# Down projection and final norm of a decoder layer, token-major instead of feature-major

### What is the reference?

```python
def rms_norm(x, gain):
    xf = x.astype(jnp.float32)
    y = xf * lax.rsqrt(jnp.mean(xf * xf, axis=-1, keepdims=True) + EPS)
    return (y * gain.astype(jnp.float32)).astype(x.dtype)

def hybrid_layer(...):
    ...
    x = x + rms_norm(merged @ w_out, norm_mix_post)
    h = rms_norm(x, norm_ffn_pre)
    f = (jax.nn.silu(h @ w_ffn_gate) * (h @ w_ffn_up)) @ w_ffn_down
    return x + rms_norm(f, norm_ffn_post)
```

### What does the change do?

The columns of the down weights are put in another order, so that the first two chunks hold the even feature tiles and the last two the odd ones. Chunk `i` of the four is no longer folded: ScalarE copies one half of the bank (64 partitions) to the other partitions' rows, VectorE adds the other half from PSUM into `y_tok`, ScalarE squares that with a sum along the row, and VectorE multiplies by the gain. Tokens stay on partitions, so the norm is one number for each partition. The last pass is one multiply-and-add instruction for each of three column ranges, all on VectorE, each followed by its store. In the middle of the feed-forward TensorE turns the residual `x2` to the same layout and spreads the gain row over the partitions; ScalarE copies both from PSUM. The row is a new load of 8 KB. A Sqrt on a constant is added ahead of the last eviction. The piece before the last is loaded in tiles too.

```diff
@@ -250,7 +250,7 @@
 
 LOADS = [("h", 0), ("x", 0), ("x", 1), ("h", 1), ("x", 2), ("x", 3)] + own_units(0, PIECES)
 
-TILEWISE = (("h", 0), ("x", 0), ("p", PIECES - 1))
+TILEWISE = (("h", 0), ("x", 0), ("p", PIECES - 2), ("p", PIECES - 1))
 
 
 def slot_of(load):
@@ -315,7 +315,15 @@
     return SCAN_AT.get(s)
 
 
-OUT_PARTS = (slice(0, 6), slice(6, 11), slice(11, KT))
+OUT_PARTS = (slice(0, 448), slice(448, 768), slice(768, 1024))
+TURN_X2_AT = tuple(AT["p", M_FFN + 40 + 2 * r] for r in range(3))
+
+
+def down_part(n):
+
+    i = n - C_DOWN
+    rows, other = slice(OWN * (i // 2), OWN * (i // 2) + OWN), slice(OWN - OWN * (i // 2), P - OWN * (i // 2))
+    return i, rows, other, slice(512 * (i % 2), 512 * (i % 2) + 512)
 
 
 def build(nc, A, out):
@@ -401,6 +409,15 @@
         x2 = at_kb("x2", 148, [P, KT, OWN])
         xg = at_kb("xg", 189.5, [P, KT, OWN])
         og2 = at_kb("og2", 160, [P, KT, OWN])
+        gain_row = at_kb("gain_row", 181.5, [1, D])
+        gain_tok = at_kb("gain_tok", 136, [P, 1024])
+        o_tok = at_kb("o_tok", 140, [P, 1024])
+        y_tok = at_kb("y_tok", 144, [P, 1024])
+        yg_tok = at_kb("yg_tok", 148, [P, 1024])
+        x2_tok = at_kb("x2_tok", 152, [P, 1024])
+        y_sq = at_kb("y_sq", 201.5, [P, 512])
+        sums = at_kb("sums", 205.375, [P, 2])
+        rs_tok = at_kb("rs_tok", 205.4375, [P, 1])
         f_st = at_kb("f_st", 164, [P, FF // P, OWN])
         act_t = at_kb("act_t", 201.5, [P, 2, 4 * OWN])
         mul_t = at_kb("mul_t", 199.5, [P, 2, 4 * OWN])
...
...
@@ -562,9 +582,12 @@
                 if load == ("p", M_OUT + 6):
                     sp.wait_ge(y_made, 1)
                     sp.dma_start(x_own[:], A["x_own"]).then_inc(own_in, 16)
-            for kts, made in zip(OUT_PARTS, ((out_made, 1), (out_made, 2), (out_pool, 1))):
-                sp.wait_ge(*made)
-                sp.dma_start(out[:, kts, :], og[:, kts, :]).then_inc(stored, 16)
+                if load == ("p", M_FFN + 20):
+                    sp.wait_ge(merged, 8)
+                    sp.dma_start(gain_row[:], A["gain_row"]).then_inc(row_in, 16)
+            for i, cols in enumerate(OUT_PARTS):
+                sp.wait_ge(out_made, i + 1)
+                sp.dma_start(out[:, cols], o_tok[:, cols]).then_inc(stored, 16)
             sp.wait_ge(stored, 16 * len(OUT_PARTS))
 
         @block.tensor
@@ -615,6 +638,8 @@
                 _, n, j = STREAM[m]
                 if j == 0 and n >= 2:
                     pe.wait_ge(ev_done, n - 1)
+                if j == 0 and n >= C_DOWN + 2:
+                    pe.wait_ge(y_added, n - C_DOWN - 1)
                 if n < C_VO:
                     pe.wait_ge(dil_made, j + 1)
                 elif n == C_VO:
@@ -837,6 +862,33 @@
                     mm = nc.tensor.matmul(ps[:, 6, 0:OWN], ones[:, :], sq[:, kt, :], start=kt == 0, stop=kt == KT - 1)
                 mm.then_inc(r2_bc, 1)
 
+            def turn_x2(r):
+
+                if r:
+                    pe.wait_ge(kept_x2, r)
+                else:
+                    pe.wait_ge(x2_made, 1)
+                if r == 0:
+                    for k in range(8):
+                        mm = nc.tensor.transpose(ps[:, 2 + k // 4, P * (k % 4):P * (k % 4) + P],
+                                                 x2[:, 2 * k:2 * k + 2, :].rearrange("p k n -> p (k n)"), ident[:, :])
+                else:
+                    pe.wait_ge(row_in, 16)
+                    rows = slice(OWN * (r - 1), OWN * r)
+                    for c in range(2):
+                        at = 1024 * (r - 1) + 512 * c
+                        mm = nc.tensor.matmul(ps[rows, 2 + c, :], ones[0:1, 0:OWN], gain_row[0:1, at:at + 512],
+                                              start=True, stop=True)
+                mm.then_inc(turned_x2, 1)
+
+            def token_square_sums():
+
+                for c in range(2):
+                    pe.wait_ge(y_squared, 3 + c)
+                    for rows in (slice(0, OWN), slice(OWN, P)):
+                        mm = nc.tensor.matmul(ps[rows, 7, 0:1], fold[:, :], sums[:, c:c + 1], start=c == 0, stop=c == 1)
+                mm.then_inc(y_summed, 1)
+
             ffn = AT["p", M_FFN]
             for s, unit in enumerate(UNITS):
                 if s == SOFTMAX:
@@ -861,14 +913,15 @@
                     ssm_outputs()
                 if s == ffn + 3:
                     ffn_norm_sums()
+                if s in TURN_X2_AT:
+                    turn_x2(TURN_X2_AT.index(s))
                 n = ended_at(s - 1)
-                if n is not None and s != ffn:
+                if n is not None and s != ffn and n < C_DOWN:
                     fold_chunk(n)
                 n = ended_at(s - 3)
-                if n is not None and (C_OUT <= n < C_FFN - 1 or n >= C_DOWN):
-                    sum_squares(n - C_OUT if n < C_FFN else 4 + n - C_DOWN)
-            fold_chunk(CHUNKS - 1)
-            sum_squares(7)
+                if n is not None and C_OUT <= n < C_FFN - 1:
+                    sum_squares(n - C_OUT)
+            token_square_sums()
 
         @block.scalar
         def _(act):
@@ -890,6 +943,15 @@
             def evict(n):
 
                 act.wait_ge(piece_done, own_up_to(last_piece(n)))
+                if n >= C_DOWN:
+                    i, rows, other, _ = down_part(n)
+                    if i >= 2:
+                        act.wait_ge(y_added, i - 1)
+                    else:
+                        act.wait_ge(fold_done, n - 2)
+                    nc.scalar.activation(ev[rows, (n - 1) % 2, :], ps[other, 4 + n % 2, :], ACT.Copy
+                                         ).then_inc(ev_done, 1)
+                    return
                 if n == C_V1:
                     dst = v1[:, :]
                 else:
@@ -923,11 +985,16 @@
                     if i >= 2:
                         act.wait_ge(merged, i - 1)
                     nc.scalar.activation(act_t[:, i % 2, :], t_bank(n), ACT.Sigmoid).then_inc(t_used[n % 2], 1)
-                elif C_OUT <= n < C_FFN or n >= C_DOWN:
+                elif n >= C_DOWN:
+                    i, rows, _, cols = down_part(n)
+                    act.wait_ge(y_added, i + 1)
+                    if i == 0:
+                        act.wait_ge(f_made, FFC)
+                    nc.scalar.activation(y_sq[rows, :], y_tok[rows, cols], ACT.Square,
+                                         accum_out=sums[rows, i % 2:i % 2 + 1]).then_inc(y_squared, 1)
+                elif C_OUT <= n < C_FFN:
                     act.wait_ge(fold_done, folds_after(n))
-                    i = n - C_OUT if n < C_FFN else n - C_DOWN
-                    if n == C_DOWN:
-                        act.wait_ge(r2_bc, 1)
+                    i = n - C_OUT
                     nc.scalar.activation(sq[:, 4 * i:4 * i + 4, :], tiles(t_bank(n)), ACT.Square).then_inc(squared, 1)
                 elif C_FFN <= n < C_DOWN and (n - C_FFN) % 2 == 0:
                     i = (n - C_FFN) // 2
@@ -997,8 +1064,15 @@
                         ACT.Copy, scale=gains[:, 0, kt:kt + 1])
                 ins.then_inc(px_ev, 1)
 
-            def root(count):
-                act.wait_ge(n_var, count)
+            def keep_x2(r):
+
+                act.wait_ge(turned_x2, r + 1)
+                rows = slice(OWN * (r - 1), OWN * r) if r else slice(0, P)
+                nc.scalar.activation((gain_tok if r else x2_tok)[rows, :],
+                                     ps[rows, 2:4, :].rearrange("p a n -> p (a n)"), ACT.Copy).then_inc(kept_x2, 1)
+
+            def root():
+                act.wait_ge(n_var, 1)
                 nc.scalar.activation(rs_n[:, :], rs_n[:, :], ACT.Sqrt).then_inc(n_root, 1)
 
             def x_square(i):
@@ -1024,7 +1098,7 @@
                 if s == ffn:
                     evict(C_FFN - 1)
                     turned(C_FFN - 1)
-                    root(1)
+                    root()
                 n = ended_at(s - 1)
                 if n is not None and s != ffn:
                     evict(n)
@@ -1075,9 +1149,14 @@
                 if s == ffn + 3:
                     act.wait_ge(r2_var, 1)
                     nc.scalar.activation(r2_n[:, 0, :], r2_n[:, 0, :], ACT.Sqrt).then_inc(r2_root, 1)
+                if s - 1 in TURN_X2_AT:
+                    keep_x2(TURN_X2_AT.index(s - 1))
+
+            nc.scalar.activation(rs_tok[:, :], ones[:, 0:1], ACT.Sqrt)
             evict(CHUNKS - 1)
             turned(CHUNKS - 1)
-            root(2)
+            act.wait_ge(y_var, 1)
+            nc.scalar.activation(rs_tok[:, :], rs_tok[:, :], ACT.Sqrt).then_inc(y_root, 1)
 
         @block.vector
         def _(dve):
@@ -1137,6 +1216,16 @@
                 if n < C_Q or n in C_A or n == C_V1:
                     return
                 if C_GLU <= n < C_UP and (n - C_GLU) % 2 or C_FFN <= n < C_DOWN and (n - C_FFN) % 2 == 0:
+                    return
+                if n >= C_DOWN:
+                    i, rows, _, cols = down_part(n)
```

(74 more changed lines are left out.)

### What did one profiled run look like?

How to read it: one execution, slowest core, us unless ns; L and a number is a source line. 1 busy time by engine, 2 the same in 40 slices (tenths; PEclk the granted TensorE clock), 3 DMA queues, 4 the chain that set the end, 5 groups by cost and what they waited for, 6 DMA issues and landing times.

```text
span 848.8 us, 10671 instructions; the slowest of 8 cores (839.5 to 848.8 us)
## 1 busy us (share of the span) xinstructions
PE 701.0 (83%) x3769; PEld 353.6 (42%) x3769; DVE 196.5 (23%) x522; ACT 127.4 (15%) x214; POOL 92.1 (11%) x104
## 2 busy tenths in 40 slices
PE   5889989999989999999969967776777677666674
PEld 4454546646488459544434322222222222222122
DVE  3452201468663775012131000000000000000002
ACT  5531111212011042121111100000000000000001
POOL 0038606605000200000020000000000000000001
PEclk9999998999999999999979999999999999999997
DMA  8979999999889999999999999999999999999992
GB/s 225 331 254 295 329 250 319 305 301 327 298 262 335 337 349 336 341 340 338 344 337 345 345 339 337 345 346 338 336 341 347 345 336 342 346 347 329 344 356 98
DMA packets 49522, 271.93 MB, mean 320 GB/s; under 512 B 14016, under 2 KB 14528, under 8 KB 17600
## 3 DMA queue, kind: packets, MB, share of 16 engines
q1 hardware_dynamic: 47312, 262.35, 92.4%
q10 hardware_dynamic: 2160, 8.91, 3.2%
HBM read 268.62 MB, written 2.62 MB: 320 GB/s over the span
## 4 chain that ended last, share of the span: by engine, by line
PE 40%; SPq 32%; DMA 17%; DVE 5%; issue 3%; ACT 2%; ACTq 0%; DVEq 0%
SPq L555 29%; PE ps L657 19%; DMA raw<-w 12%; PE ps L610 4%; PE ps L733 4%; PE ps L648 2%; DMA raw<-wh 2%; PE ps L691 2%; DMA raw<-x_t 2%; DMA u_d<-u_st 1%; PE ps L597 1%; PE ps L675 1%; PE ps L653 1%; SPq L536 1%; PE ps L752 1%
## 5 line engine op out<-in xcount | busy, mean ns | idle before, releaser
L657 PE MATMUL ps<-raw,h_st 128*64 128x512 f32 x704 | 170.8, 609 | 68.4 <-DMA raw<-w 62.4
L657 PEld LDWEIGHTS ps<-raw,h_st 128*64 128x64 f32 x704 | 50.2, 138 | 171.2 <-issue 170.3
L657 PE MATMUL ps<-raw,f_st 128*64 128x512 f32 x352 | 86.3, 612 | 39.4 <-DMA raw<-w 39.4
L657 PE MATMUL ps<-raw,h_dil 128*64 128x512 f32 x416 | 100.9, 615 | 4.6 <-DMA raw<-w 4.6
L733 PEld LDWEIGHTS ps<-fold,ev 128*128 128x128 f32 x440 | 54.0, 192 | 44.4 <-issue 43.9
L733 PE MATMUL ps<-fold,ev 128*128 128x64 f32 x440 | 60.9, 280 | 5.3 <-ACT ev L910 5.3
L657 PEld LDWEIGHTS ps<-raw,f_st 128*64 128x64 f32 x352 | 25.6, 138 | 94.6 <-issue 94.3
L1187 DVE TENSOR_TENSOR f_st<-ps,act_t 128x256 f32<-128x256 f32 x11 | 4.7, 424 | 244.4 <-PE ps L733 244.4
L657 PEld LDWEIGHTS ps<-raw,h_dil 128*64 128x64 f32 x416 | 28.0, 139 | 55.1 <-issue 54.6
L1522 POOL TENSOR_TENSOR og<-og,rs_n 128x320 f32<-128x320 f32 x1 | 1.2, 1236 | 397.3 <-DVE rs_n L1304 397.3
L910 ACT ACTIVATE ev<-ps,rstd 128x512 f32<-128x512 f32 x22 | 15.1, 687 | 189.9 <-PE ps L657 188.5
(11 more groups left out here) (205 smaller groups left out, 706.4 us busy)
## 6 DMA issues: line engine op xcount, KB each, us to landing
raw<-w SPq DMA_DIRECT2D x235, 1024.0 KB, 32.2
raw<-wh ACTq DMA_DIRECT2D x6, 1024.0 KB, 9.5
raw<-x_tok SPq DMA_DIRECT2D x4, 1024.0 KB, 17.5
raw<-x_t SPq DMA_DIRECT2D x3, 1024.0 KB, 12.8
u_d<-u_st ACTq DMA_DIRECT2D x8, 256.0 KB, 7.9
raw<-wh SPq DMA_DIRECT2D x4, 256.0 KB, 7.8
raw<-x_t SPq DMA_DIRECT2D x4, 256.0 KB, 7.2
raw<-wh SPq DMA_DIRECT2D x1, 1024.0 KB, 10.4
```

The source lines that it names most:

```text
L657: mm = nc.tensor.matmul(o[rows, :], own(4 * j + k), w[:, k, :], start=first and k < 2, stop=last and k >= 2)
```

### What were the times without the change?

| | us |
|---|---|
| Time before, median of 2 runs | 851.73 (850.08 to 853.39) |
| The profiled execution's own time | 850.36 |
| Its span on the slowest core (core 7) | 848.8 (others from 839.5) |
| TensorE matmuls, busy | 701.0 (83% of the span) |
| VectorE, busy | 196.5 (23%) |
| ScalarE, busy | 127.4 (15%) |
| GpSimd, busy | 92.1 (11%) |

### What was expected?

The prediction took the weights to bound the kernel from the feed-forward on, so only the end counts: 5.0 us from the chain and 0.5 us from the tiles, together 5.5 us of 851.7, giving 846.2 us, range 843 to 849.5 us.

### Did it help?

Change in run time: -0.66%.

The changed kernel took 847.67 us (median of 30 runs) where the kernel before took 853.23 us beside it; the ratio is 0.9934, with a 95% interval of 0.9918 to 0.995. That is 5.6 us less (4.3 to 7.0, worked out from the ratio and 853.23 us). The forecast was 5.5 us less: 846.2 us, counted from a time before of 851.7 us, in a range of 843 to 849.5 us. Medians are over all executions; ratios compare those at the usual granted clock alone, as some executions are slower at a lower clock, and the profile of the run with the piece before the last loaded whole, further down, is one of these (874.5 us on its slowest core).

The account below looks back on a forecast made before the run.

Parts of the forecast that it names:

- That the down projection waits for weights: From the feed-forward on: TensorE waits for weights, so foldings and sums removed and transposes and broadcasts added lie in slack.
- The chain at the end: Behind the last matmul, to the end of the last pass: 5.7 us instead of 10.65, so 5.0 us less.
- the square with its accumulator: Behind the last matmul: ScalarE's Square of 512 columns with its accumulator, about 0.8 us.
- the one-column matmuls: Sums of the norm behind the last matmul: about 0.4 us, below the 1.08 of a folding.
- scale, root and reciprocal: Norm factors of one column behind the sums: about 0.6 us, with the Sqrt table loaded earlier in ScalarE's idle time.
- the fused passes: Last work on VectorE: three passes of 448, 320 and 256 columns, about 1.7 us.
- eviction, addition and handovers: Behind the last matmul: eviction 0.60 us, addition of the halves 0.69 us, handovers some 0.9 us.
- The 10.65 us that the forecast started from: Kernel before, from TensorE's end at 835.50 to the end of the last addition at 846.15.
- alike on every core: Whole kernel: the gain of 5.5 us, under one per cent, was to come on every core alike.
- That the tiles give 0.5 us: End of the down projection: tiles let TensorE begin the piece before the last 0.60 us sooner, counted as 0.5 us.
- the strongest way to come out slower: End of the weight stream: four quarter-size loads land later and delay the last weights, ending at 854 us; chance of slower 0.02.
- That the store stays at 2.6 us: Very end of the kernel: the final store, about 2.6 us, does not change.

### Why was the prediction right, and which of its steps missed?

**The main cause.** The kernel got 5.6 us faster (4.3 to 7.0) because the chain of work behind the last matmul on weights got shorter: from 12.5 us on a typical core to 7.5 us, and from 13.3 to 7.5 us on the slowest cores of the two profiled executions. The change has two parts: the token-major norm, and the tiles, that is, the piece before the last loaded in four transfers of 256 KB instead of one of 1 MB. With the token-major part alone the kernel took 0.9943 of the time before (0.9905 to 0.998) with 7.5 to 7.7 us behind the last matmul. With the tiles alone, the 12.5 us stayed and the ratio was 1.0045 (1.0011 to 1.008) in one run and 1.0012 (0.999 to 1.0035) in a longer one.

**That the down projection waits for weights, so that work taken from its first three chunks gives nothing.** This held as far as the runs can tell. What goes from there is a folding and a sum for each chunk, six stretches (the forecast counted eight). With matmuls of that size put back the time behind the last matmul stayed at 7.5 us, and on the core that was followed TensorE went on to wait for weights within a piece of each of the six stretches of 1.10 us. The ratio of that run, 0.9957 (0.9927 to 0.9988), is too wide to show it by itself.

**The chain at the end, forecast at 5.7 us instead of 10.65.** This is the time from the end of the last matmul to the end of the last pass on VectorE. It measured 5.26 us. The 0.4 us by which the forecast was too long are spread over its terms: the square with its accumulator took 0.71 us (0.8 forecast), the one-column matmuls 0.28 (0.4), scale, root and reciprocal 0.52 (0.6), the fused passes 1.54 (1.7); eviction, addition and handovers came as forecast. Stage by stage, by the ends of the instructions, on a core of before with the full clock through the sums (core 0) and on the slowest core after (core 6):

| stage, us | before | after | less |
|---|---|---|---|
| eviction from PSUM | 0.76 | 0.75 | 0.01 |
| folding by TensorE; after: halves added by VectorE | 1.32 | 0.79 | 0.53 |
| square; after with its row sum | 0.49 | 0.81 | -0.32 |
| sums by matmuls | 1.22 | 0.43 | 0.79 |
| scale | 0.32 | 0.27 | 0.05 |
| root; before with the table load | 1.64 | 0.29 | 1.35 |
| reciprocal | 0.64 | 0.27 | 0.37 |
| last passes | 3.46 | 1.65 | 1.81 |
| sum | 9.85 | 5.26 | 4.59 |

Of the stages before, on core 0, the folding, the table load with the root, and the reciprocal:

```profile
833.22 1.08 PE L733 MATMUL ps<-fold,ev 128*128 128x64 f32 x8 [1.00 <-ACT ev L910]
...
836.41 1.28 ACT L1002 ACT_TABLE_LOAD   x1 [1.63 <-DVE rs_n L1302]
837.71 0.26 ACT L1002 ACTIVATE rs_n<-rs_n 128x64 f32<-128x64 f32 x1
...
838.06 0.55 DVE L1304 RECIPROCAL rs_n<-rs_n 128x64 f32<-128x64 f32 x1 [1.73 <-ACT rs_n L1002]
```

Two of the lines of the table were tried by themselves. With the table load back in front of the root the time behind the last matmul was 8.8 us instead of 7.5, so the early load is worth 1.3 us. With each last pass in two instructions again it was 8.6 to 8.8 us, so the fused pass is worth 1.1 us. The other lines are read from the two traces and were not tried one by one.

**The 10.65 us that the forecast started from are not a typical core's.** On core 7, the slowest before, the sums over the features took 1.88 us, on core 0 only 1.08. The rows of stretches before and during these sums, in the trace of before, first core 0 and then core 7 (us of the stretch; busy time of TensorE, its weight loads, VectorE, ScalarE, GpSimd; granted clock; DMA share; GB/s):

```profile
832.20:834.90 2.70, 1.10 (x9) 0.97 (x9) 0.02 (x1) 0.98 (x2) 0.00 (x0) 1.00 0.00 0
834.90:836.10 1.20, 1.08 (x8) 0.96 (x8) 0.41 (x1) 0.00 (x0) 0.00 (x0) 1.00 0.00 0
```

```profile
835.50:838.10 2.60, 1.08 (x9) 0.97 (x8) 0.00 (x0) 0.98 (x2) 0.00 (x0) 1.00 0.00 0
838.10:840.10 2.00, 1.88 (x8) 1.72 (x8) 0.42 (x1) 0.00 (x0) 0.00 (x0) 0.54 0.00 0
```

The granted clock of core 7 had fallen from 1.00 to 0.54, close to the lower of TensorE's two levels (1.2 of 2.4 GHz), after a stretch in which TensorE was busy 1.08 of 2.60 us; core 0, no busier ahead of its sums, kept 1.00. So the forecast's 5.0 us for the chain holds 0.8 us that core 7 lost to the clock; core 4 lost 0.45 us, and six cores none, so the gain is not alike on every core, as it was forecast to be. With the new chain such a fall costs little: on core 2 after, at 0.50, the last one-column matmuls took 0.38 us instead of 0.28.

**That the tiles give 0.5 us: this step missed.** The reasoning was that TensorE waited 0.60 us for the piece before the last, while the last piece was there by its turn, so that a start 0.5 us earlier would end 0.5 us earlier. But the last piece was only just there at its turn, and could not be used sooner. Each transfer raises its semaphore in 16 steps, and TensorE goes by the last of them. The last landings in the traces, read from these steps (us):

```
before, core 7: last landing of the whole piece 831.72; of the four tiles 832.31, 832.95, 833.60, 834.24
after,  core 6: of the eight tiles 831.57, 832.26, 832.94, 833.58, 834.21, 834.82, 835.45, 836.09
                first landing of the last tile 833.26
```

The Trainium skill says on "DMA: Bandwidth & Descriptors", under "Why a DMA increments its semaphore by 16 and not by 1", that each engine taking part adds one when its own data has landed, and that only the full 16 mean all data. The trace agrees: the 16 increments of one tile of 256 KB spread over 833.26 to 836.09. The weight loads of TensorE after, on core 6, follow these last landings:

```profile
834.32 0.33 PEld L682 LDWEIGHTS ps<-raw,f_st 128*64 128x64 f32 x2 [0.44 <-issue]
834.92 0.19 PEld L682 LDWEIGHTS ps<-raw,f_st 128*64 128x64 f32 x2 [0.28 <-issue]
835.56 0.19 PEld L682 LDWEIGHTS ps<-raw,f_st 128*64 128x64 f32 x2 [0.44 <-issue]
836.19 0.19 PEld L682 LDWEIGHTS ps<-raw,f_st 128*64 128x64 f32 x2 [0.44 <-issue]
```

They come 0.1 us behind 834.21, 834.82, 835.45 and 836.09. The last matmul ends 837.26 - 836.09 = 1.17 us behind the last landing. Before, with the piece whole, it ended 835.50 - 834.24 = 1.26 us behind it, and 1.18 to 1.27 us on all eight cores. So the tiles were worth at most 0.1 us: what TensorE can save is bounded by the slowest engine's last landing, and there the 3.65 us of the two pieces had only just fitted. The tiles also tended to land later, which the forecast had named as the strongest way to come out slower: from the last landing of the piece ahead to its own, the piece before the last took 2.45 to 2.53 us whole on the eight cores before, and 2.60 to 4.02 us in tiles on the eight after. On the slowest cores it was 2.53 against 2.68 us, about as much as the tiles could give; whether the tiles cost time is open, as the longer run with the tiles alone leaves up to 3 us of cost possible.

**That the store stays at 2.6 us: this step missed too, by 0.35 us.** The store is the time from the end of the last pass to the end of the span. It takes 2.3 us now. Before, the third store, whose part GpSimd had ready at 845.21, was issued behind the second, which waited for VectorE's end at 846.15. The stores in the two traces, before and after:

```profile
L567 SPq DMA_DIRECT2D out_t<-og x3: 343/344/383, 844.6 to 846.7; - x3
```

```profile
L590 SPq DMA_DIRECT2D out_t<-o_tok x3: 344/357/419, 841.7 to 842.6; - x3
```

The last one started 846.7 - 846.15 = 0.55 us behind the last pass before, and 842.6 - 842.52 = 0.1 us behind it after. All transfers took 1.8 to 2.0 us to land.

**The sum.** Forecast: 5.0 for the chain, 0.5 for the tiles, nothing for the store, 5.5 together. Read from the traces: on a typical core 4.6 for the chain, 0.35 for the store and under 0.1 for the tiles, 5.0 together; on the slowest cores 5.4, 0.35 and 0.1, 5.8 together. The measured 5.6 us (4.3 to 7.0) lies between and can't tell them apart. That the chain behind the last matmul would give nearly all of the gain was right; that the sum came out so close is partly luck. The 0.5 us for the tiles did not come, and the store gave 0.35 us that was counted as nothing. Within the chain, too, two errors run against each other: it started from the 10.65 us of core 7, 0.8 us above a typical core, and priced the new chain 0.4 us too long.

### What carries over to other kernels?

Where a kernel is bound by loads up to its end, read the work behind the last matmul as a chain of its own, on every core: a table load (1.3 us here), a second instruction for each pass (1.1 us) or a store queued behind another (0.35 us) is paid there, while the foldings and sums put back between the loads showed no cost. Keep on partitions the index over which a norm does not sum (here the token), so that its factors are one column; scale, root and reciprocal then cost 0.16 to 0.20 us each here, and multiply and add become one instruction. Before splitting the last load further, compare the end of the last matmul with the last landing of the last load, not with the wait ahead of the piece before it.

### What did the runs show of the hardware that was not expected?

The landing of one 256 KB tile on 16 engines was spread over 2.8 us at the end of the stream (833.26 to 836.09), while the slowest engine landed its shares of successive tiles every 0.61 to 0.69 us. Here the weight stream ended with its slowest engine.

Sharing the last passes between VectorE and GpSimd may have gained less than it seemed to. In the trace of before, on core 0 (start us, us):

```profile
838.72 0.56 DVE L1438 TENSOR_TENSOR og<-og,rs_n 128x384 f32<-128x384 f32 x1
838.76 1.24 POOL L1522 TENSOR_TENSOR og<-og,rs_n 128x320 f32<-128x320 f32 x1 [394.71 <-DVE rs_n L1304]
839.39 1.02 DVE L1439 TENSOR_TENSOR og<-og,x 128x384 f32<-128x384 f32 x1
840.14 0.99 POOL L1523 TENSOR_TENSOR og<-og,x 128x320 f32<-128x320 f32 x1
840.34 1.14 DVE L1438 TENSOR_TENSOR og<-og,rs_n 128x320 f32<-128x320 f32 x1
...
841.58 0.49 DVE L1439 TENSOR_TENSOR og<-og,x 128x320 f32<-128x320 f32 x1
```

The VectorE pass of 320 columns that ran alone took 0.49 us. The two that began while a GpSimd pass was under way took 1.02 us (384 columns) and 1.14 us (320), and ended 0.41 and 0.35 us behind GpSimd's; the one that began 0.04 us ahead of GpSimd's first took 0.56 us for 384 columns although GpSimd ran beside it. That looks as if the later of two passes waited for the earlier, but no run takes the sharing away by itself, so it is not shown. In the changed kernel with two instructions a range, VectorE did all 1024 columns by itself in 2.87 us; before, it needed 3.35 us (838.72 to 842.07) for 704 of them, with GpSimd at the other 320. The operands are laid out differently in the two, so this is no clean price of the sharing.
